# S5 input weights: the sum of the two halves moved from VectorE into TensorE's turn

### What does this kernel compute?

```python
def s5_direction(u, h0_re, h0_im, a_re, a_im, log_dt, b_re, b_im, c_re, c_im, reverse):
    lam = lax.complex(a_re, a_im)
    a_bar = jnp.exp(lam * jnp.exp(log_dt)[:, None])
    b_bar = ((a_bar - 1.0) / lam)[..., None] * lax.complex(b_re, b_im)
    bu = lax.complex(jnp.einsum('blgp,gnp->blgn', u, jnp.real(b_bar)),
                     jnp.einsum('blgp,gnp->blgn', u, jnp.imag(b_bar)))
    pos = n_tok - 1 if reverse else 0
    bu = bu.at[:, pos].add(a_bar * lax.complex(h0_re, h0_im))
    _, hs = lax.associative_scan(_scan_combine, (a_seq, bu), reverse=reverse, axis=1)
    y = (jnp.einsum('blgn,gpn->blgp', jnp.real(hs), c_re)
         - jnp.einsum('blgn,gpn->blgp', jnp.imag(hs), c_im))
    return y, jnp.real(hs[:, pos]), jnp.imag(hs[:, pos])

def mixer(h, l, st_delta, st_re, st_im):
    proj = h @ w_in[l]
    ...                                  # Gated-DeltaNet branch y_a
    y_f, hf_re, hf_im = s5_direction(ug, st_re[:, 0], ..., False)
    y_r, hb_re, hb_im = s5_direction(ug, st_re[:, 1], ..., True)
    y_s = jax.nn.gelu((y_f + y_r + s5_d[l] * ug).reshape(bsz, n_tok, S5_W))
    y_s = y_s * jax.nn.sigmoid(y_s @ w_glu[l] + b_glu[l])
    y_b = y_s @ w_br_b[l]
    merged = jax.nn.sigmoid(gate_a) * y_a + jax.nn.sigmoid(gate_b) * y_b
    return merged @ w_out[l]
```

### Which lines change?

VectorE no longer waits for the imaginary half and no longer adds. TensorE waits for both halves and, in place of one transpose for each of the 8 tiles, does two plain products with the identity as the moving side, which accumulate in PSUM. GpSimd, which used to wait for the addition before it overwrote `wt_im`, now waits for the turn of the block before.

```diff
--- before.py
+++ after.py
@@ -1852,7 +1852,7 @@
                     if b < NB:
                         scaled_weights(b)
                         if b:
-                            pool.wait_ge(s_wre, b)
+                            pool.wait_ge(s_turned, b)
                         input_weights(pool, b, 1).then_inc(s_wim, 1)
                     if b:
                         output_weights(b - 1)
@@ -1863,10 +1863,12 @@
                 def turn_weights(b):
 
                     pe.wait_ge(s_wre, b + 1)
+                    pe.wait_ge(s_wim, b + 1)
                     if b:
                         pe.wait_ge(s_w, b)
                     for n in range(DG):
-                        mm = pe.transpose(turned[:, n, :], flat(wt[0][:, n, :, :]), K.ident[:, :])
+                        pe.matmul(turned[:, n, :], flat(wt[0][:, n, :, :]), K.ident[:, :], start=True, stop=False, skip_group_check=True)
+                        mm = pe.matmul(turned[:, n, :], flat(wt[1][:, n, :, :]), K.ident[:, :], start=False, stop=True, skip_group_check=True)
                     mm.then_inc(s_turned, 1)
 
                 def kernel_rows(b, d):
@@ -2009,10 +2011,7 @@
                     dve.wait_ge(s_bs, b + 1)
                     if b:
                         dve.wait_ge(s_turned, b)
-                    input_weights(dve, b, 0)
-                    dve.wait_ge(s_wim, b + 1)
-                    dve.drain()
-                    dve.tensor_tensor(wt[0][:, :, :, :], wt[0][:, :, :, :], wt[1][:, :, :, :], ALU.add).then_inc(s_wre, 1)
+                    input_weights(dve, b, 0).then_inc(s_wre, 1)
 
                 def states(b):
```

### Where does the old version spend its time?

One profiled execution on the slowest core, in us unless ns is written; L12 is line 12 of the kernel. 1 busy time (PEld: TensorE's weight loads), 2 busy tenths in 40 slices (PEclk: granted clock), 3 DMA queues, 4 the chain that ended last, 5 costly groups with the idle time before them and its releaser, 6 DMA issues. The chain is left out here.

```text
span 1529.5 us, 31112 instructions; the slowest of 8 cores (1500.1 to 1529.5 us)
## 1 busy us (share of the span) xinstructions
PE 1154.3 (75%) x10810; PEld 937.8 (61%) x10810; DVE 960.9 (63%) x2038; ACT 609.6 (40%) x1275; POOL 502.3 (33%) x584
## 2 busy tenths in 40 slices
PE   4518888788778778799996380578777786969997
PEld 2115666576567556666665380467666676868997
DVE  2455775657665765653333997788888763756765
ACT  2252643345334633263323230234333333646654
POOL 1042330322133222213222945787666621000000
PEclk9658996999799988899998765656666766979999
DMA  8902300020002000213214141222222315875775
GB/s 259 297 1 70 91 15 16 15 84 15 17 14 81 12 22 15 68 30 82 63 36 141 56 138 60 72 70 85 79 79 79 87 41 129 253 241 168 266 246 157
DMA packets 76008, 143.33 MB, mean 94 GB/s; under 512 B 20688, under 2 KB 42848, under 8 KB 75856
## 3 DMA queue, kind: packets, MB, share of 16 engines
q1 hardware_dynamic: 58304, 134.68, 28.5%
q10 hardware_dynamic: 16896, 5.24, 1.7%
q0 software_dynamic: 656, 1.43, 0.6%
HBM read 132.42 MB, written 8.91 MB: 92 GB/s over the span
## 5 line engine op out<-in xcount | busy, mean ns | idle before, releaser
L266 PE MATMUL bank<-hn,w_pair 128*128 128x396 bf16 (+5 forms) x2112 | 372.0, 327 | 13.2 <-DVE k_ch L1232 6.4
L266 PEld LDWEIGHTS bank<-hn,w_pair 128*128 128x128 bf16 x2112 | 209.0, 103 | 125.0 <-issue 40.3
L251 POOL TENSOR_TENSOR w_pair<-w_raw,w_pair 128x1024 bf16<-128x1024 f32 x52 | 114.0, 2192 | 329.5 <-ACT w_pair L242 327.7
L242 ACT ACTIVATE w_pair<-w_raw 128x1024 bf16<-128x1024 f32 x156 | 162.9, 1047 | 141.7 <-PE s5p_bank L266 38.6
L251 DVE TENSOR_TENSOR w_pair<-w_raw,w_pair 128x1024 bf16<-128x1024 f32 (+1 forms) x104 | 126.5, 1216 | 73.4 <-ACT w_pair L242 71.1
L1879 PE MATMUL s_banks<-cc,b_scaled 128*16 128x128 f32 x256 | 57.1, 399 | 72.9 <-ACT k_rows L1955 61.4
L266 PE MATMUL tail_bank<-hn,w_pair 128*128 128x192 bf16 x1056 | 91.5, 250 | 5.2 <-DVE hn L2314 4.1
L266 PEld LDWEIGHTS tail_bank<-hn,w_pair 128*128 128x128 bf16 x1056 | 88.9, 99 | 8.0 <-issue 7.4
L1232 DVE SCALAR_TENSOR_TENSOR k_ch<-bank,conv_w_t,k_ch 128x128 f32<-128x128 f32 (+1 forms) x256 | 76.4, 353 | 18.6 <-ACT k_ch L1063 12.9
L1879 PEld LDWEIGHTS s_banks<-cc,b_scaled 128*16 128x16 f32 x256 | 31.8, 134 | 90.0 <-issue 78.2
L1232 DVE SCALAR_TENSOR_TENSOR v_ch<-bank,conv_w_t,v_ch 128x128 f32<-128x128 f32 (+1 forms) x256 | 76.8, 353 | 12.9 <-ACT v_ch L1063 6.1
(11 more groups left out here) (432 smaller groups left out, 2565.6 us busy)
## 6 DMA issues: line engine op xcount, KB each, us to landing
w_raw<-in_w_gu SPq DMA_DIRECT2D x44, 512.0 KB, 5.1
w_raw<-in_w_qkvz SPq DMA_DIRECT2D x32, 512.0 KB, 3.7
ada_raw<-in_w_ada SPq DMA_DIRECT2D x24, 512.0 KB, 4.1
ada_raw<-in_w_ada_rows SPq DMA_DIRECT2D x16, 512.0 KB, 6.2
w_raw<-in_w_down SPq DMA_DIRECT2D x16, 512.0 KB, 4.9
u_block<-scratch_u SPq DMA_DIRECT2D x16, 320.0 KB, 4.2
x_t<-in_x SPq DMA_DIRECT2D x8, 560.0 KB, 8.2
pos_t<-in_pos SPq DMA_DIRECT2D x8, 560.0 KB, 7.0
```

Of the source, the lines that this page charges most:

```text
L242: act.activation(K.w_pair[:, q % PAIRS, 0, 0:kt, :], K.w_raw[:, q % RAW, 0:kt, :], ACT.Copy).then_inc(K.w_high, 1)
L251: eng.tensor_tensor(K.w_pair[:, q % PAIRS, 1, 0:kt, :], K.w_raw[:, q % RAW, 0:kt, :], K.w_pair[:, q % PAIRS, 0, 0:kt, :], ALU.subtract).th ...
L266: mm = pe.matmul(out, K.w_pair[:, q % PAIRS, w, k, :], x(a, k), start=begin and i == 0, stop=end and i == n - 1)
```

### How fast was the old version?

| what | us |
|---|---|
| time, median of 3 runs | 1533.72 (1529.42 to 1535.53) |
| span of the profiled execution, slowest core (core 4) | 1529.5 |
| spans of the 8 cores | 1500.1 to 1529.5 |
| PE busy (matmuls) | 1154.3 (75%) |
| DVE busy | 960.9 (63%) |
| ACT busy | 609.6 (40%) |
| POOL busy | 502.3 (33%) |
| the 32 products for `wt_re` on DVE, L1743 | 47.4, mean 1521 ns |

### What was predicted before the run?

The prediction took a loop through GpSimd and TensorE, about 18.5 us per block against 18.0, as the new bound; 15 times 0.5 us gave about +8 us and 1542 us, with 1514 to 1562 holding 8 times in 10.

### What happened to the run time?

Change in run time: +1.0%.

The changed kernel took 1547.67 us (median of 5, 1545.51 to 1549.37) against 1533.72 us: 1.0100 times the time before, 95% interval 1.0076 to 1.0124, so about 14 us slower. Executions in which the cores of one die ran at a lower clock are left out of all ratios here. The profiled execution is core 3, span 1546.2 us.

A forecast was written before the change was run, and what follows sets the result against it.

The forecast's parts named there:

- VectorE sets the pace before the change, with only short waits: S5 stage: VectorE, busy 232 of about 280 us, was said to set the 18.0 us between additions.
- The addition is worth up to 24 us on VectorE: VectorE, S5 stage: dropping one addition and its drain was to save up to 1.5 us in each of 16 blocks.
- The turn becomes longer, 4.2 to 7.4 us, by estimate 6.4: TensorE, each block: 16 plain products, shown as 32 instructions, were to replace 8 instructions that took 1.97 us.
- A moved release closes a loop through GpSimd: S5 stage: imaginary half, output weights, first kernel rows, turn and hand-overs were to sum to about 18.5 us per block.
- The removed addition is no longer what limits: S5 stage: the loop's 18.5 us against 18.0 was to add 0.5 us in 15 intervals, about +8 us.
- TensorE's pause of 10.66 us is mostly filled: TensorE, S5 stage: its standstill of 10.66 us once in two blocks was to be mostly taken up.
- The strongest way to the other side: S5 stage: higher clock, turn 4.2 us, loop 16.3, VectorE pacing again, 1517 us; faster by over 0.5% given 0.32.

### Why was the prediction right in its direction, and what it missed?

The main cause of the loss is the moved release. GpSimd has one buffer for the imaginary half of a block's input weights. Before the change it was free as soon as VectorE had added it; after it, only when TensorE has turned both halves. Below, the first is called the early release and the second the late one; a second buffer with the turn two blocks before as its release is early too. With a second buffer and the wait one block looser, and otherwise the same arithmetic, the kernel took 1499 us, 2.1% less than before the change; with the second buffer in place but the wait left as it was, it took 1549.78 us, as much as the 1547.67 us of the change itself. So the wait costs about 3% (1.0095 less 0.9791, 47 us) and turns a gain of 2.1% into a loss of 1.0%.

Point by point:

- *VectorE sets the pace before the change, with only short waits.* Roughly. In the 280 us of the stage it waited some 42 us, up to 5.0 us at a time, longest in total for the store of an earlier output (18.4 us).
- *The addition is worth up to 24 us on VectorE.* About right where GpSimd is released early. With the turn of 16 products and an early release in both, the kernel took 0.9902 of the time before with the addition and 0.9791 without it: 1.1%, some 17 us. With the late release and a turn of 8 transposes nothing was won by leaving it out (1.0047 with it, 1.0035 without).
- *The turn becomes longer, 4.2 to 7.4 us, by estimate 6.4.* The range holds, the estimate was too high: with the higher granted clock (0.76 in the stage, 0.66 before) the 16 turns took 4.4 to 6.3 us, 5.0 on average. Added to the kernel before, the longer turn made it 1% faster. With the late release it does cost time: the changed kernel with its turn cut to 8 transposes of the real half took 1534.95 us, ratio 1.0035 and not 1.0100.
- *A moved release closes a loop through GpSimd, and this loop is the new limit at about 18.5 us a block.* The release was the right suspect: GpSimd waited 80.2 us for turns where it had waited for no turn before, while its wait for the block's B and C transfer fell from 72.5 to 12.4 us. But the pure loop was shorter than the sum. In the round from 1159.56 to 1176.60 us the imaginary half took 3.0 us, the output weights 7.4, the kernel rows 1.8, the turn 4.4 and the hand-overs 0.4: 17.0 us. Rounds of 17.0 to 17.7 us alternated with others of 20.6 to 22.6 us, so that the starts of the imaginary half came 19.4 us apart (1043.51 to 1237.49 us, 10 rounds).
- *The removed addition is no longer what limits, so only the loop counts: plus 8 us.* This is the step that failed; the loss was 14 us, and the stage became 18 us longer. With its measured terms the loop stays under the 18.0 us a block of the kernel before, and by the prediction's own sum the change would have won time: that the sum came out on the right side is in part luck. It let VectorE keep its old durations. But the later start puts GpSimd's imaginary half and output weights on top of VectorE's small instructions: four instructions on 16x16 elements (`k_rows`), 340 ns each before, took 836 ns each, and five small groups together 108.9 us instead of 40.4. Those 68 us outweigh the addition (22.1 us), its waits (4.2 us) and the shorter wait for the store of the outputs (18.4 to 1.0 us). Part of them lies on the path: the round of 22.6 us hangs on a stretch of VectorE almost without a pause, in which these groups take 8.4 us instead of 2.7. VectorE also waits 28.7 us for the turn instead of 7.0, but it waits as long (28.8 us) in the kernel of 1499 us, so this does not explain the loss.
- *TensorE's pause of 10.66 us is mostly filled.* Only in part. Its waits before the kernel rows fell from 72.9 to 52.0 us.
- *The strongest way to the other side: the denser TensorE work lifts the clock, and about 1 us a block is won.* Its condition came true, and the loop came out shorter than summed, 17.0 us in the round above; its end did not come true, because the delayed GpSimd stretched VectorE. With the release alone moved and TensorE's work left as it was, the kernel was already 0.5% slower and `k_rows` at 553 ns. With the release early, the long turn went together with a clock of 0.79 and with 1% less time.

The Trainium skill, page "SBUF — State Buffer", section "Who interferes with whom", says that a VectorE instruction with two SBUF inputs contends with a GpSimd instruction that reads SBUF, and one with at most one SBUF input does not, outside the 2-port modes. The traces agree on the large groups: `k_rows`, `slot_states`, `h_products` and `g_in` with two SBUF inputs went from 340, 330, 345 and 404 ns to 836, 1001, 951 and 840, and the reduction with one stayed at 2020 and 2019. One small copy with a single SBUF input does vary (156 to 1762 ns in the kernel before), and no run shows in which mode it ran. In the changed kernel's own trace the four `k_rows` instructions of a block took 3.16 to 3.71 us while GpSimd worked on the stage and 0.70 us in the last two blocks, when it had finished. So that GpSimd's work stretches them is shown; the port itself is argued from this pattern. How much of the 3% comes from the stretching and how much from the late start alone was not separated.

What stays open is why the long turn alone gained 1%. The higher clock on TensorE's other work and a better alignment of GpSimd with VectorE came together in that run. With two buffers, a turn of 8 transposes at a clock of 0.65 took 0.981 and 0.983 of the time before, and one of 16 products at 0.79 took 0.979, so the longer turn and the higher clock nearly cancel there; for the kernel before nothing separates the clock from the alignment.

### What carries over to other kernels?

When work moves to another engine, follow the buffers as well as the instructions: whoever reads a buffer last sets when its writer may start again, and an engine that stood idle a third of the stage can drag the one that limits. Look at the mean of instructions that the change does not touch: the same small instructions at 340 ns and 836 ns were the trace's own sign that two engines had been moved on top of each other. Before giving up such a change, try one more buffer; here it was worth 3%. And test the parts of a change together as well as alone: the longer turn was free with the early release and cost 0.65% with the late one.

### What did the runs show of the hardware?

VectorE's instructions on 16x16 elements with both operands in SBUF took from 276 to 836 ns on average in these kernels. Four of them took 3.16 to 3.71 us where GpSimd's products ran beneath them and 0.70 us where GpSimd had nothing to do. And 16 plain f32 products per block on TensorE in place of 8 transposes, 32 instructions for 8, did not lengthen the kernel in either comparison with an early release: 0.9902 against 1, and 0.979 against 0.981 and 0.983, with the granted clock of the stage at 0.79 against 0.66 and at 0.79 against 0.65. In all four kernels with 16 products the stage's granted clock was 0.76 to 0.79, in all four with 8 transposes 0.65 to 0.68; whether the kind or the number of the instructions lifts it, no run separates.
